# Folding the Hyena transforms of an encoder layer into half-length sums and differences

## What was changed

The tables are no longer cosine and sine with 512 rows but cosine plus sine and cosine minus sine with 256 rows, made on the chip and with even frequencies ahead of odd ones. The inputs are folded first: v and the filter taps become the sum and the difference of the first half and the reversed second half. A forward transform of one frequency tile then has 2 instead of 4 row tiles. The backward one writes two half-length parts of 256 columns, into PSUM banks that a product with a zero row opens, and the result is unfolded on VectorE with a part that ScalarE copies. The filter spectra keep their four row tiles. Beside this: sequence 0 is projected in the first four units before sequence 1 is; sums over channel tiles for the layer norm are made partly on GpSimd; the reversed decay rows come by an indirect DMA; the late rows are the last of the final norm.

```diff
+        PLUS_SUM, MINUS_SUM = at("plus_sum", 12, [P, HN, L]), at("minus_sum", 20, [P, HN, L])
...
 @block.sync
-            for t in range(TT):
+            for t in range(LT):
+                load_rows(t)
...
+            load_w(0, 0, 0)
+            load_w(0, 0, 1)
+            for t in range(LT, TT):
+                load_rows(t)
+            load_w(0, 0, 2)
+            load_w(0, 0, 3)
...
 @block.gpsimd
-            pool.wait_ge(table_hi, 2)
-            nc.gpsimd.tensor_tensor(SIN[1][:], TABLE_RAW[1][:], SIN[0][:].bitcast(F32), ALU.subtract).then_inc(sin_lo, 1)
...
+            nc.gpsimd.tensor_tensor(CSUM[:], CONV[:, 0, :, :], CONV[:, 1, :, :], ALU.add).then_inc(tile_sum, 1)
...
+            nc.gpsimd.tensor_tensor(CSUM[:], CSUM[:], CONV[:, 2, :, :], ALU.add).then_inc(tile_sum, 1)
+            pool.wait_ge(w_used, len(UNITS))
+            pool.wait_ge(table_in, 96)
+            nc.gpsimd.tensor_tensor(BACK_PLUS_SUM[:], BACK_RAW[0][:], BACK_RAW[1][:], ALU.add).then_inc(back_sum, 1)
+            nc.gpsimd.tensor_tensor(BACK_MINUS_SUM[:], BACK_RAW[0][:], BACK_RAW[1][:], ALU.subtract).then_inc(back_sum, 1)
+            pool.wait_ge(back_sum, 2)
+            for n, (table, total) in enumerate(((BACK_PLUS, BACK_PLUS_SUM), (BACK_MINUS, BACK_MINUS_SUM))):
+                pool.wait_ge(table_hi, 3 + n)
+                nc.gpsimd.tensor_tensor(table[1][:], total[:], table[0][:].bitcast(F32), ALU.subtract).then_inc(back_lo, 1)
+            for half in range(2):
+                pool.wait_ge(ln_sq, 2 * half + 2)
+                nc.gpsimd.tensor_tensor(LNSQ[2 * half][:], LNSQ[2 * half][:], LNSQ[2 * half + 1][:],
+                                        ALU.add).then_inc(square_sum, 1)
...
 @block.scalar
             def hyena_high(s):
+                act.wait_ge(norm_col, 3)
+                act.wait_ge(y_mm, LT * (s + 1))
+                for ct in range(KC):
+                    nc.scalar.activation(ALPHA[s][:, ct, :], PS[:, 4 + ct, 0:H], ACT.Copy,
+                                         scale=NORMC[:, ct:ct + 1]).then_inc(alpha_ready, 1)
...
 @block.vector
+                        steps.then(V.tensor_tensor(VSUM[:], first, last, ALU.add))
+                        V.tensor_tensor(first, first, last, ALU.subtract).then_inc(v_folded, 1)
...
-            dve.wait_ge(table_hi, 1)
-            low(COS[1][:], TABLE_RAW[0][:], COS[0][:], cos_lo)
+            dve.wait_ge(w_used, len(UNITS))
+            dve.wait_ge(table_in, 96)
+            for total, op in ((PLUS_SUM, ALU.add), (MINUS_SUM, ALU.subtract)):
+                V.tensor_tensor(total[:].rearrange("p m (o x) -> p m o x", o=2), permuted(TABLE_RAW[0]), permuted(TABLE_RAW[1]),
+                                op).then_inc(table_sum, 1)
...
+                if lt == 0:
+                    for n, (table, total) in enumerate(((PLUS, PLUS_SUM), (MINUS, MINUS_SUM))):
+                        dve.wait_ge(table_hi, n + 1)
+                        low(table[1][:], total[:], table[0][:], table_lo)
+                if lt % 2 == 0:
+                    continue
...
+                steps.did(V.tensor_tensor(FOLD[0][:], HF[0][:], HF[1][:], ALU.add))
+                steps.then(V.tensor_tensor(FOLD[1][:], HF[0][:], HF[1][:], ALU.subtract))
...
             def hyena_out(s):
                 for ct in range(KC):
-                    V.scalar_tensor_tensor(X0[:, ct, :], PS[:, 4 + ct, :], NORMC[:, ct:ct + 1], X0[:, ct, :],
-                                           ALU.mult, ALU.mult).then_inc(uy_ready, 1)
+                    beta, y = PS[:, 4 + ct, H:L], UNFOLDED[s][ct % 2]
+                    dve.wait_ge(alpha_ready, s * KC + ct + 1)
+                    steps.did(V.scalar_tensor_tensor(y[:, 0:H], beta, NORMC[:, ct:ct + 1], ALPHA[s][:, ct, :], ALU.mult, ALU.add))
+                    steps.then(V.scalar_tensor_tensor(y[:, H:L][:, ::-1], beta, NORMC[:, KC + ct:KC + ct + 1],
+                                                      ALPHA[s][:, ct, :], ALU.mult, ALU.add))
+                    V.tensor_tensor(X0[:, ct, :], y[:], X0[:, ct, :], ALU.mult).then_inc(uy_ready, 1)
...
-            final_variance(TT)
-            final_variance(6)
+            for t in range(2, TT):
+                final_rows(t)
+                if t + 3 <= TT:
+                    final_variance(t + 3)
             late_rows()
...
 @block.tensor
+            for j in range(4):
+                pe.wait_ge(w_lo, split_count((0, 0, j)))
+                pe.wait_ge(hT_lo, xT_bank_last(2 * j))
+                for k in range(KD):
+                    if j == 0:
+                        pe.wait_ge(hT_lo, k + 1)
+                    unit_half(j, k, 0)
+                    if (j, k) in AFTER:
+                        x_T(AFTER[j, k])
...
             def transform(s, f):
-                for q, table in enumerate((COS, SIN)):
-                    for m in range(LT):
+                for q, table in enumerate((PLUS, MINUS)):
+                    folded = 1 - q if is_odd(f) else q
+                    for m in range(HN):
+                        row = s * LT + HN * folded + m
                         mm = product(PS[:, 2 * (f % 2) + q, :], table_tile(table, m, f),
-                                     (VT[0][:, s * LT + m, :], VT[1][:, s * LT + m, :]), m == 0, m == LT - 1)
+                                     (VT[0][:, row, :], VT[1][:, row, :]), m == 0, m == HN - 1)
...
             def back(s, f):
                 if f == 0:
...
+                    for ct in range(KC):
+                        nc.tensor.matmul(PS[:, 4 + ct, :], ZERO[:], PLUS[0][0:1, 0, :], start=True, stop=False)
-                for q, (y, table) in enumerate(((YRE, COS), (YIM, SIN))):
+                for q, (y, table) in enumerate(((YRE, BACK_PLUS), (YIM, BACK_MINUS))):
+                    half = 1 - q if is_odd(f) else q
...
-                        mm = product(PS[:, 4 + ct, :], (y[0][:, f, part], y[1][:, f, part]),
-                                     (table[0][:, f, :], table[1][:, f, :]), f == 0 and q == 0, f == LT - 1 and q == 1)
+                        mm = product(PS[:, 4 + ct, half * H:(half + 1) * H], (y[0][:, f, part], y[1][:, f, part]),
+                                     (table[0][:, f, :], table[1][:, f, :]), False, f == LT - 1 and q == 1)
```

More of the change, by code:

```diff
@@ L140, in hybrid_encoder_kernel @@
         HF = [at(f"filter_taps{i}", 56 + 4 * i, [P, 2 * DC]) for i in range(2)]
-        HSUM = at("filter_even_odd", 64, [P, 2 * DC])
+        HSUM = [at(f"filter_even_odd{i}", (64, 48)[i], [P, 2 * DC]) for i in range(2)]
         HABS = at("filter_abs", 68, [P, 2 * DC])
@@ L155, in hybrid_encoder_kernel @@
         UB = (at("hyena_out_hi", 56, [P, KC, 2, L], F32R), at("hyena_out_lo", 72, [P, KC, 2, L], F32R))
-        LNSQ = [at(f"ln_square{i}", 185 + 4 * i, [P, 2, L]) for i in range(2)]
+        CSUM = at("channel_tile_sum", 152, [P, 2, L])
+        LNSQ = [at(f"ln_square{i}", 185 + 4 * i if i < 2 else 148 + 4 * i, [P, 2, L]) for i in range(KC)]
         LNRS = at("ln_rstd", 164, [P, 2, L])
@@ L300, in hybrid_encoder_kernel, with xT_bank_free, xT_bank_last @@
         UNITS = [(s, i, j) for s in range(3) for i in range(SECTIONS[s][0]) for j in range(SECTIONS[s][1])]
+        XT_BANK = (0, 1, 3, 5, 2, 4, 6, 7, 1, 3, 5, 1, 3, 5, 1, 3)
+        def xT_bank_free(g):
+            before = [p for p in range(g) if XT_BANK[p] == XT_BANK[g]]
+            return before[-1] + 1 if before else 0
+        def xT_bank_last(bank):
+            return max(g for g in range(2 * KD) if XT_BANK[g] == bank) + 1
         def use_of(s, i, j):
@@ L333, in seq_rows, with is_odd, half_turn @@
             return src[(t % LT) * P:(t % LT + 1) * P, :]
+        TAP_TILE = (0, 2, 1, 3)
+        def is_odd(f):
+            return f >= HN
+        def half_turn(f):
+            o, i = f // HN, f % HN
+            return HALF_TURN[:, o, 2 * i:2 * i + 1], HALF_TURN[:, o, LT + 2 * i:LT + 2 * i + 1]
         FC = [(a, min(512, F - a)) for a in range(0, F, 512)]
@@ L429, in _ @@
                     sp.dma_start(W4[:], ffn_w4).then_inc(taps_in, 16)
-                    sp.dma_start(DECAY[:], decay.rearrange("(t p) n -> p t n", p=P)).then_inc(taps_in, 16)
+                    sp.dma_start(DECAY[:, 0:HN, :], decay[0:H, :].rearrange("(t p) n -> p t n", p=P)).then_inc(taps_in, 16)
+                    for o in range(2):
+                        for half in range(2):
+                            at_col = where["cos_half"][0] + half
+                            sp.dma_start(HALF_TURN[half * P // 2:(half + 1) * P // 2, o, :],
+                                         small.rearrange("(p o) c -> o p c", o=2)[o, :, at_col:at_col + 7]).then_inc(skip_in, 16)
                 after = unit_after(s, i, j)
@@ L441, in _ @@
                     sp.wait_ge(w_lo, len(UNITS) - 3 + j)
-                    table = (cosine, sine)[j // 2]
-                    sp.dma_start(TABLE_RAW[j // 2][:], table.rearrange("(t p) n -> p t n", p=P)).then_inc(table_in, 16)
```

(157 more changed lines are left out.)

227 lines of the change are left out of this document (113 added, 114 removed).

## The computation

```python
def hybrid_layer(x, ...):
    h = rmsnorm(x, norm1_g)
    z = h @ w_in + b_in                       # 1024 -> 4608
    a_in, hy_in, g_in = split(z)
    a = glu(a_in); a = depthwise_conv31(a); a = silu(layernorm(a))
    y_a = a @ conv_w_out + conv_b_out
    x0, x1, v = split(depthwise_conv3(hy_in)) # 512 channels each
    k_fft = hyena_filter_spectrum(L, ...)     # sine network, decay, normalized by sum of |h|
    v = x1 * v
    v = long_conv(v, k_fft) + hy_skip * v     # irfft(rfft(v, 2L) * k_fft)[:L]
    y_b = (x0 * v) @ hy_w_out + hy_b_out
    g_a, g_b = split(sigmoid(g_in))
    x = x + (g_a * y_a + g_b * y_b) @ w_o
    return x + expert_choice_moe(rmsnorm(x, norm2_g), ...)   # 16 experts, 64 tokens of each sequence
# y_prompt, y_sample = rmsnorm(hybrid_layer(x), norm_f_g) for each of the two sequences
```

## Baseline

| what | us |
|---|---|
| median of three runs (range) | 1603.59 (1601.98 to 1604.80) |
| the profiled execution: its time / its span | 1600.33 / 1598.5 |
| TensorE busy in the span | 1515.7 |
| VectorE busy / ScalarE busy / GpSimd busy | 1162.2 / 808.6 / 169.8 |
| first transpose on TensorE starts at | 13.51 |
| last projection product is followed by the channel sums (L1440) at | 427.64 |
| one product of VectorE in `products`, PSUM by SBUF, 128x512 | 0.68 |
| one SBUF sum of VectorE, 128x512, undisturbed (L1083) | 0.68 |
| channel sums (L1440) / sums of squares (L1503), all on TensorE | 7.2 / 7.0 |
| last final rows on VectorE end, before their store, at | 1588.2 |

### One profiled run, no edit

How to read it: one execution, slowest core, us unless ns; L and a number is a source line. 1 busy time by engine, 2 the same in 40 slices (tenths; PEclk the granted TensorE clock), 3 DMA queues, 4 the chain that set the end, 5 groups by cost and what they waited for, 6 DMA issues and landing times.

```text
span 1598.5 us, 18749 instructions
## 1 busy us (share of the span) xinstructions
PE 1515.7 (95%) x7012; PEld 1259.6 (79%) x7012; DVE 1162.2 (73%) x955; ACT 808.6 (51%) x747; POOL 169.8 (11%) x119
## 2 busy tenths in 40 slices
PE   5999999999999999999389999999999999999993
PEld 4788888888658888878268888888888888888883
DVE  6316887667667645432768888888888888888886
ACT  6212322111233211232357777777777777777775
POOL 1000000000104500001101011111011111011110
PEclk9999999999999999999689999999999999999997
DMA  7110323232200134463799999999999999999994
GB/s 220 41 52 14 92 53 103 89 106 84 94 27 0 53 106 158 138 211 151 282 325 365 377 375 377 376 375 379 380 375 378 375 375 376 383 376 377 375 373 173
DMA packets 217642, 373.30 MB, mean 234 GB/s; under 512 B 7899, under 2 KB 85787, under 8 KB 217596
## 3 DMA queue, kind: packets, MB, share of 16 engines
q1 hardware_dynamic: 210524, 346.96, 61.2%
q0 software_dynamic: 7072, 25.69, 5.3%
HBM read 341.17 MB, written 31.46 MB: 233 GB/s over the span
## 4 chain that ended last, share of the span: by engine, by line
PE 93%; DVE 3%; DMA 1%; ACT 1%; issue 1%; SPq 0%; POOLq 0%; POOL 0%; DVEq 0%; ACTq 0%
PE ps L1370 29%; PE ps L1372 29%; PE ps L1371 29%; PE ps L1644 1%; PE ps L1638 1%; PE ps L1593 1%; DMA x_rows<-in_x_sample 1%; PE ps L1503 0%; PE ps L1440 0%; PE ps L1614 0%; DVE final_rows L1321 0%; DVE top_index L1245 0%; PE ps L1460 0%; PE ps L1453 0%; DMA slot_tokens<-tok_rows,rows_to_gather 0%
## 5 line engine op out<-in xcount | busy, mean ns | idle before, releaser
L961 DVE TENSOR_TENSOR expert_lo<-expert_raw,expert_hi 128x2048 fp32r<-128x2048 f32 (+1 forms) x288 | 604.2, 2112 | 94.4 <-ACT expert_hi L651 93.3
L651 ACT ACTIVATE expert_hi<-expert_raw 128x2048 fp32r<-128x2048 f32 (+1 forms) x288 | 511.3, 1777 | 183.0 <-PE ps L1372 179.2
L1370 PE MATMUL ps<-expert_hi,slot_tokens_T_hi 128*128 128x512 f32 (+1 forms) x768 | 290.5, 378 | 4.8 <-DVE slot_tokens_T_lo L961 2.4
L1372 PE MATMUL ps<-expert_hi,slot_tokens_T_lo 128*128 128x512 f32 (+1 forms) x768 | 285.6, 372 | 0.0
L1371 PE MATMUL ps<-expert_lo,slot_tokens_T_hi 128*128 128x512 f32 (+1 forms) x768 | 285.6, 372 | 0.0
L1370 PE MATMUL ps<-hT_hi,w_hi 128*128 128x512 f32 x576 | 224.8, 390 | 0.4 <-DVE hT_lo L973 0.4
L1372 PE MATMUL ps<-hT_hi,w_lo 128*128 128x512 f32 x576 | 224.2, 389 | 0.0
L1371 PE MATMUL ps<-hT_lo,w_hi 128*128 128x512 f32 x576 | 224.1, 389 | 0.0
L1370 PEld LDWEIGHTS ps<-expert_hi,slot_tokens_T_hi 128*128 128x128 f32 x768 | 144.5, 188 | 28.4 <-issue 3.9
L1372 PEld LDWEIGHTS ps<-expert_hi,slot_tokens_T_lo 128*128 128x128 f32 x768 | 144.5, 188 | 20.5
L1371 PEld LDWEIGHTS ps<-expert_lo,slot_tokens_T_hi 128*128 128x128 f32 x768 | 144.7, 188 | 19.1
(11 more groups left out here) (235 smaller groups left out, 1902.6 us busy)
## 6 DMA issues: line engine op xcount, KB each, us to landing
expert_raw<-in_w_gate SPq DMA_DIRECT2D x64, 1024.0 KB, 8.9
expert_raw<-in_w_up SPq DMA_DIRECT2D x64, 1024.0 KB, 9.4
expert_raw<-in_w_down SPq DMA_DIRECT2D x64, 1024.0 KB, 8.1
expert_raw<-in_w_gate SPq DMA_DIRECT2D x32, 768.0 KB, 6.5
expert_raw<-in_w_up SPq DMA_DIRECT2D x32, 768.0 KB, 6.9
expert_raw<-in_w_down SPq DMA_DIRECT2D x32, 768.0 KB, 9.2
w_raw<-in_w_in SPq DMA_DIRECT2D x36, 512.0 KB, 4.5
gate_spill<-gate_stage SPq DMA_DIRECT2D x16, 512.0 KB, 3.1
```

The costliest lines, as they stand in the source:

```text
L651: nc.scalar.activation(out, src, ACT.Copy, **scale).then_inc(s, 1)
L961: V.tensor_tensor(out, src, high_part.bitcast(F32), ALU.subtract).then_inc(s, 1)
L1370: nc.tensor.matmul(out, a[0], b[0], start=first, stop=False)
L1372: return nc.tensor.matmul(out, a[1], b[0], start=False, stop=last)
```

## Measured

The edit saved 1.1% of the run time.

| what | before | after |
|---|---|---|
| median of four runs, us (range) | 1602.78 (1601.33 to 1604.80) | 1584.30 (1583.60 to 1588.47) |
| the profiled execution: time / span | 1600.33 / 1598.5 | 1584.08 / 1582.2 |
| TensorE / VectorE / GpSimd busy | 1515.7 / 1162.2 / 169.8 | 1483.1 / 1193.5 / 192.4 |

The ratio after to before is 0.9889, 95% interval 0.9868 to 0.9910, so about 18 us faster.

What follows compares the result with a forecast made beforehand. The prediction took TensorE as the busy engine, with VectorE setting the preparation and GpSimd with VectorE pacing the transforms. Its terms, 9 - 8 + 10 + 3 - 1 + 2 = 15 us, gave 1588.5 us, range 1568 to 1601 us.

Steps and rivals of the forecast that it cites:

- Start: First products: sequence 0 starts once its own rows are ready, about 17 us instead of 29.69; gain about 9 us.
- Preparation: Last projection to first spectrum product: VectorE's longer row of operations and its exclusion with GpSimd lose 8 us.
- Transforms: Forward and backward transforms: TensorE's work shrinks, but it waits for GpSimd and VectorE; gain only about 10 us.
- about 7 us a tile: Transforms, per frequency tile: GpSimd's three passes with VectorE's two sums between them; 58 us for eight.
- 7 x 7 + 9 = 58: Transforms: about 7 us per frequency tile, plus 9 us for the longer unfolding of sequence 0.
- 30 or more: Transforms: the gain in us that TensorE's work alone would give.
- the bound of 65 us: Transforms: upper end of TensorE's work after the change, 87 us becoming 45 to 65.
- Smaller terms: Layer-norm sum products, gain 3 us; zeroing products, loss 1 us; late rows at the end, gain 2 us.
- spectra stage: Layer-norm sums: half of their products go; gain 3 us.
- zeroing products: Added products that zero; loss 1 us.
- The end: Final norm: late rows moved behind the others; gain 2 us.
- The strongest way to the other side: Exclusion costs 14 us in preparation, unfolding takes the whole transform gain, idle TensorE's clock falls; near 1610 us; slower: 0.06.

Runs made afterwards that it cites:

- two other executions: Changed kernel with ScalarE's SiLU and high part one frequency tile later, 1578.52 us; changed kernel with GpSimd's scaling on 2 of 512 columns, 1580.53 us.

## Afterwards

### Why the prediction was right in its sum and wrong in one mechanism

The change took about 18 us off, 1602.8 to 1584.3 us, and 15 were forecast. The main cause is not the folded transforms but the two ends: with the early projection of sequence 0 and the new order of the final norm alone, the kernel took 1588.12 against 1603.11 us, 15 us less by the medians and 14 by the ratio (0.9913, interval 0.9889 to 0.9938). Folding, with its tables and the layer-norm sums, added only 2.9 us in the spans (1585.1 to 1582.2) and 3.8 us by the medians.

- Start, forecast 9 us, first product at about 17 us: the first product began at 16.79 us instead of 29.69, and the end of the projection moved by 7.8 us, since transposes of sequence 1 now stand among the products. The mechanism was right and its size 1.2 us too high.
- Preparation, forecast a loss of 8 us from GpSimd and VectorE excluding each other: the stage went from 27.5 to 34.6 us, a loss of 7.1. With GpSimd's four table passes replaced by ScalarE copies it took 30.7, so exclusion is 3.9 of it. In two other executions with the same code in this stage it took 36.5 us, as one more sum of VectorE ran into a GpSimd pass; measured from there exclusion is 5.8 of 9.0 us. In both cases 3.2 us are left. VectorE's row of operations was 4.1 us longer (busy 25.3 against 21.2 us), which would account for them; that tap products of TensorE at the lower clock (granted 0.50 to 0.61, four of them in 3.78 instead of 1.98 us) have a part in it is not shown. The size was right; the cause given was somewhat over half of it.
- Transforms, forecast a gain of 10 us: the stage went from 92.6 to 82.5 us, a gain of 10.0. Here the mechanism failed, and that the gain came out as forecast is luck. The step was "about 7 us a tile", because VectorE's sums must fit between GpSimd's passes, for all eight tiles. Measured were 8.3 us for the tiles of sequence 0, set by a ring: GpSimd scales a convolution tile, ScalarE takes its SiLU and high part first and the next high part of the products after that, GpSimd waits for it. Moving SiLU behind the next high parts in ScalarE's order, with the same work, cut the round to 6.0 us, the stage to 73.8 us and the kernel to 1578.5 us. The same round of 8.3 us was in the trace of before, hidden behind TensorE, with its releaser printed beside it ("2.97 <-ACT y_re_hi"). Without the ring, exclusion alone thus sets 6.0 us and not 7. The sum came out because two errors nearly cancelled: from GpSimd's low part for the first tile (488.47 us) to that for the last one (547.79 us) it was 59.3 us with the unfolding of sequence 0 in it, against 7 x 7 + 9 = 58 by the forecast. The four longer rounds to the first tile of sequence 1 took 33.2 us where 28 were forecast; the last three and the unfolding took 26.1 where 30 were. The working also had two slips: eight tiles at 7 us are 56 us and not 58, and TensorE's work going from 87 to between 45 and 65 us leaves 22 to 42 us and not "30 or more".
- The backward products of half width cost 0.12 us each, about half of 0.23, although each still loads its weights; the bound of 65 us for TensorE's work was far too careful, and 45 us would have been near.
- Smaller terms: the spectra stage gained 1.9 us instead of 3. Its sums of squares fell from 7.0 to 3.6 us, but eight of its first products ran at the lower clock, 0.42 instead of 0.23 us apart (granted 0.68 from 454 to 459 us), after TensorE had waited 2.29 us for the filter's norm. The zeroing products took 1.1 and 2.0 us where 1 us in all was forecast; they lie within the transforms. The end gained 4.1 us instead of 2: besides the 2.6 us of late rows taken from in front of the final rows, the last indirect store now follows 0.3 us after the one before it, where it had stood 8.3 us until the rows under it were stored.
- The strongest way to the other side, a loss that ends near 1610 us, had three parts, and each came true in a smaller size: exclusion cost 3.9 to 5.8 us in the preparation and not 14, the unfolding took only part of the gain, in two waits of 11.4 and 4.5 us, and TensorE did fall to its lower clock after waits, for some products.

The terms as measured, in the spans (start, preparation, spectra, transforms, the stretch up to the experts, end): 7.8 - 7.1 + 1.9 + 10.0 - 0.4 + 4.1 = 16.3 us.

### What to carry to other kernels

When TensorE's share of a stage is halved, look in the trace of before for every ring of waits among the other engines and measure its round: it is the floor of the new stage, even if today it costs nothing. Such a ring can arise between pieces of work that do not depend on each other, when an engine takes them in program order: here ScalarE began a high part at 504.38 us, behind a SiLU, though its input was there at 502.65. So try the order first; one move on ScalarE gave about 6 us. And count preparation and unfolding as part of a transform that is folded: 10.0 us won in the transforms were met by 7.1 lost ahead of them, while the plain start and end brought 14.

### What the runs showed of the hardware

Backward matmuls of 256 columns with a new weight tile each, in the timeline of TensorE, changed kernel:

```profile
504.30 0.28 PE L1509 MATMUL ps<-back_minus_hi,y_im_lo 128*128 128x256 f32 x1
504.42 0.28 PE L1507 MATMUL ps<-back_minus_hi,y_im_hi 128*128 128x256 f32 x1
504.54 0.28 PE L1508 MATMUL ps<-back_minus_lo,y_im_hi 128*128 128x256 f32 x1
```
```profile
504.42 0.19 PEld L1508 LDWEIGHTS ps<-back_minus_lo,y_im_hi 128*128 128x128 f32 x1
504.54 0.19 PEld L1509 LDWEIGHTS ps<-back_minus_hi,y_im_lo 128*128 128x128 f32 x1
```

They follow each other every 0.12 us while each weight load is shown as 0.19 us long: the printed length of a load is no lower bound on the spacing. The Trainium skill, "TensorE: Matmul & The Clock Gate", section "Back-to-back issue gap", gives 262 cycles at 2.4 GHz for an isolated matmul of 256 columns, 0.109 us by estimate; the trace is a tenth above that.

TensorE's clock fell in gaps that were not there before: after the wait of 11.4 us (granted clock 0.68 from 536 to 544 us) the first twelve backward products took 2.7 us (538.25 to 540.98), and twelve at the full clock behind them 1.4 (541.18 to 542.60).
